# Moving a VectorE workload of a fused two-layer trunk to PSUM operands and to GpSimd

**Profile.** One profiled execution on the slowest core, in us unless ns is written; L12 is line 12 of the kernel. 1 busy time (PEld: TensorE's weight loads), 2 busy tenths in 40 slices (PEclk: granted clock), 3 DMA queues, 4 the chain that ended last, 5 costly groups with the idle time before them and its releaser, 6 DMA issues.

```text
span 2319.9 us, 83345 instructions; the slowest of 8 cores (2306.7 to 2319.9 us)
## 1 busy us (share of the span) xinstructions
PE 1810.9 (78%) x35232; PEld 1183.4 (51%) x35232; DVE 1409.0 (61%) x2232; ACT 1000.1 (43%) x1906; POOL 952.4 (41%) x926
## 2 busy tenths in 40 slices
PE   1589999787877588887758878667788858899665
PEld 0244444456765156777426667624577743344332
DVE  1576643168993458887255888534788844424565
ACT  2432220435654334565432556433366533445553
POOL 0333332266671336665134666322766523211220
PEclk9999999968997787798777899878698979999778
DMA  9456526002000000200000110000000036210202
GB/s 262 117 120 131 120 58 171 10 2 33 9 9 14 0 6 12 36 9 14 6 1 6 24 27 9 13 3 5 3 18 9 12 82 162 37 37 19 64 19 82
DMA packets 45719, 102.78 MB, mean 44 GB/s; under 512 B 4196, under 2 KB 16868, under 8 KB 43560
## 3 DMA queue, kind: packets, MB, share of 16 engines
q1 hardware_dynamic: 29064, 66.44, 9.0%
q0 software_dynamic: 16288, 31.00, 8.8%
HBM read 107.45 MB, written 20.97 MB: 55 GB/s over the span
## 4 chain that ended last, share of the span: by engine, by line
PE 58%; DVE 13%; issue 12%; ACT 8%; POOL 5%; DMA 3%; DVEq 0%; SPq 0%; ACTq 0%; POOLq 0%
PE ps L305 58%; DVE E L322 4%; POOL E L319 3%; DMA E<-ada 3%; DVE E L319 3%; POOL G L319 2%; DVE G L319 2%; ACT E L309 1%; ACT T L1023 1%; ACT E L310 1%; DVE G L322 1%; DVE FT L322 1%; DVE T L316 1%; POOL T L319 1%; DVE GST L1142 0%
## 5 line engine op out<-in xcount | busy, mean ns | idle before, releaser
L305 PE MATMUL ps<-E 64*64 64x64 bf16 (+1 forms) x18556 | 620.2, 210 | 168.8 <-issue 66.3
L305 PEld LDWEIGHTS ps<-E 64*64 64x64 bf16 x18556 | 538.2, 120 | 241.6 <-issue 224.0
L309 ACT ACTIVATE E<-ps 128x512 bf16<-128x512 f32 (+2 forms) x744 | 402.8, 568 | 413.6 <-PE ps L305 410.6
L305 PE MATMUL ps<-HT,E 128*128 128x512 bf16 (+1 forms) x1312 | 289.5, 383 | 24.0 <-ACT E L309 13.2
L319 DVE TENSOR_TENSOR E<-ps,CB 128x512 bf16<-128x512 f32 x336 | 226.6, 684 | 88.5 <-PE ps L305 87.9
L319 POOL TENSOR_TENSOR E<-E,ID 128x512 bf16<-128x512 bf16 x128 | 156.1, 1219 | 256.0 <-DVE E L319 236.6
L305 PE MATMUL ps<-G,E 64*64 64x64 bf16 (+2 forms) x3516 | 242.6, 213 | 14.7 <-issue 8.3
L305 PE MATMUL ps<-HT,G 128*128 128x512 bf16 x832 | 219.0, 420 | 16.4 <-ACT E L1001 16.4
L305 PEld LDWEIGHTS ps<-HT,E 128*128 128x128 bf16 (+1 forms) x1312 | 128.7, 99 | 182.5 <-issue 33.1
L305 PEld LDWEIGHTS ps<-G,E 64*64 64x64 bf16 (+1 forms) x3516 | 187.8, 119 | 43.4 <-issue 35.5
L319 POOL TENSOR_TENSOR E<-G,E 128x512 bf16<-128x512 bf16 (+1 forms) x80 | 97.6, 1220 | 172.9 <-ACT E L1034 92.4
(11 more groups left out here) (199 smaller groups left out, 3002.4 us busy)
## 6 DMA issues: line engine op xcount, KB each, us to landing
E<-ada SPq DMA_DIRECT2D x48, 512.0 KB, 6.1
G<-xT SPq DMA_DIRECT2D x8, 1024.0 KB, 21.8
E<-ewt POOLq DMA_DIRECT2D x32, 256.0 KB, 8.9
x<-G SPq DMA_DIRECT2D x32, 256.0 KB, 2.5
G<-ewt POOLq DMA_DIRECT2D x32, 256.0 KB, 4.8
E<-ewout POOLq DMA_DIRECT2D x2, 2048.0 KB, 18.1
o_wkv<-E SPq DMA_DIRECT2D x32, 128.0 KB, 1.8
G<-x SPq DMA_DIRECT2D x4, 1024.0 KB, 22.2
```

The costliest lines, as they stand in the source:

```text
L305: return pe.h.matmul(out, lhsT, rhs, start=start, stop=stop)
L309: return act.h.activation(out=out, in_=in_, func=ACT.Copy)
```

**Timings so far.**

| | before |
|---|---|
| time, median of 3 runs | 2334.94 us (2332.67 to 2393.77) |
| profiled execution, its own time | 2321.44 us |
| its span on the slowest core (0) | 2319.9 us |
| spans of the eight cores | 2306.7 to 2319.9 us |
| mean granted TensorE clock of the cores | 0.866 to 0.880 |
| busy over the span: PE, DVE, ACT, POOL | 78%, 61%, 43%, 41% |
| chain that ended last: PE, DVE, issue, ACT, POOL | 58%, 13%, 12%, 8%, 5% |
| groups of two-element factor operations (FT), VectorE | x128, 112.6 us busy, 918 ns each |
| the bonus products in 900 to 1080 us, TensorE (64x1, from RKB) | x384, 8.3 us busy |
| the even `sb` in 900 to 1080 us (E<-E,FT, 128x256), VectorE | x11, 803 ns each |
| start of the DVE operation on T<-T,G (once a round) | 999.78, then 1013.59 us |

**Computes.**

```python
w_raw = w0 + tanh(h @ w1) @ w2
decay = exp(-exp(-softplus(-w_raw) - 0.5))
iclr  = sigmoid(a0 + (h @ a1) @ a2)
kk    = heads(k * k_k) / max(norm, 1e-12)
k_mod = heads(k * (1.0 + (iclr - 1.0) * k_a))          # for each direction
def step(s, inp):
    s_kk = einsum('zbhvk,zbhk->zbhv', s, kk_t)
    s = s * w_t - s_kk[..., :, None] * (kk_t * a_t)[..., None, :] + v_t[..., :, None] * k_t[..., None, :]
    return s, einsum('zbhvk,zbhk->zbhv', s, r_t)
bonus = sum(r * k_mod * r_k, axis=(directions, channels)) * v
o_wkv = (groupnorm(o) * ln_w + ln_b + bonus) * silu(zw)
```

**Modification.** The second gate's tanh is written back into its PSUM bank, and VectorE reads it there for `gg` (now a `tensor_scalar` with two per-partition scalars) and for `b`. The product of kk with the exponential, `xb`, is made by GpSimd, and `b` is one operation for each half with one PSUM and one SBUF operand; the operation `b1` is gone. The decay factors `ff` go from VectorE to GpSimd as one product of 128x4. The new state `dd` goes to the second half of bank `CH1` (`DSP`) instead of SBUF; `sb`, `xs` and `out` read it from there, and the last two go from GpSimd to VectorE. The bonus becomes one product with two columns in place of two with one, VectorE sums them, and the two directions are kept apart until one GpSimd sum at the end of a head group. Some entries of the engines' lists change place, and the matmuls of `so` are split into `sv` and `oo` without being changed.

```diff
-        pool.h.tensor_copy(out=RKB[:, 0:8], in_=VEC[:, V_RK:V_RK + 8]).then_inc(*pool.tick('rk0'))
+        pool.h.tensor_copy(out=RKB[:, 0:16:2], in_=VEC[:, V_RK:V_RK + 8]).then_inc(*pool.tick('rk0'))
...
-        tt(pool, RKB[:, 8:16], VEC[:, V_RK:V_RK + 8], RKB[:, 0:8], ALU.subtract).then_inc(*pool.tick('rk'))
+        tt(pool, RKB[:, 1:16:2], VEC[:, V_RK:V_RK + 8], RKB[:, 0:16:2], ALU.subtract).then_inc(*pool.tick('rk'))
...
     def pe_ta(pe, c, m):
-        claim(pe, GA, ('act', 'ta', c, m))
+        claim(pe, GA, ('dve', 'bo', c, m))
...
-                    o = 4 * a + 2 * q + p
-                    for k in range(2):
-                        for h in range(2):
-                            x = mm(pe, PS[GB][hs(h), o:o + 1], PRB[hs(h), 2 * a + p, q * 64:(q + 1) * 64],
-                                   RKB[hs(h), 8 * k + 2 * c + p:8 * k + 2 * c + p + 1], k == 0, k == 1)
+                    o = 2 * (4 * a + 2 * q + p)
+                    jj = 2 * (2 * c + p)
+                    for h in range(2):
+                        x = mm(pe, PS[GB][hs(h), o:o + 2], PRB[hs(h), 2 * a + p, q * 64:(q + 1) * 64], RKB[hs(h), jj:jj + 2], True, True)
...
     def pe_scb(pe, c, i):
...
+        pe.wait_ge('pool', 'ao', c, i // 2)
...
     def pe_sck(pe, c, i):
+        pe.wait_ge('pool', 'ao', c, i // 2)
+        pe.wait_ge('pool', 'ro', c, i // 2)
...
     def pe_n0(pe, c, m):
+        pe.wait_ge('dve', 'bo', c, m)
+        pe.wait_ge('pool', 'ao', c, m)
...
-    def pe_so(pe, c, i):
+    def pe_sv(pe, c, i):
...
-        claim(pe, CH0, ('act', 'ob', c, i) if i < 16 else ('dve', 'ob', c, i))
-        claim(pe, CH1, ('dve', 'dd', c, m) if e else ('dve', 'xp', c, m))
+        pe.wait_ge('act', 'uu', c, i)
...
+        claim(pe, CH1, ('dve', 'xp', c, m) if e == 0 else ('dve', 'xs', c, m + 1) if m < 15 else ('dve', 'out', c, 7))
...
+    def pe_oo(pe, c, i):
+        m, e = i // 2, i % 2
+        claim(pe, CH0, ('act', 'ob', c, i) if i < 16 else ('dve', 'ob', c, i))
...
-        pe_ta(pe, c, m + 5) if T else None
...
-        pe_so(pe, c, 2 * m + 1) if S else None
+        pe_ta(pe, c, m + 5) if T else None
+        pe_sv(pe, c, 2 * m + 1) if S else None
+        pe_oo(pe, c, 2 * m + 1) if S else None
...
     def act_ta(act, c, m):
...
-        if m == 0:
-            act.wait_ge('pool', 'kkf', c, 7)
-        else:
-            act.wait_ge('dve', 'bo', c, m - 1)
-        act.h.activation(out=T512[1][:], in_=PS[GA][:], func=ACT.Tanh, scale=0.5).then_inc(*act.tick('ta', c, m))
+        act.h.activation(out=PS[GA][:], in_=PS[GA][:], func=ACT.Tanh, scale=0.5).then_inc(*act.tick('ta', c, m))
...
-    def dve_ff(dve, c, m):
...
-        dve.wait_ge('act', 'ebk', c, m)
-        dve.wait_ge('pool', 'ft0')
-        if m == 0 and c:
-            dve.wait_ge('pool', 'out', c - 1, 7)
-            dve.wait_ge('pool', 'xs', c - 1, 15)
-            dve.wait_ge('dve', 'sb', c - 1, 30)
-        a, b = 2 * pos_of(0, m), 2 * pos_of(1, m)
-        one = bass.AP(CF, C_ONE, [[NCF, 128], [0, 2]])
-        stt(dve, FT[:, 4 * m + 4:4 * m + 6], EAR[:, a:a + 2, 128], MSK[:, 4, 2 * m + 1:2 * m + 2], one, ALU.mult, ALU.mult).then_inc(*dve.tick('ff0', c, m))
-        stt(dve, FT[:, 4 * m + 2:4 * m + 4], EBK[:, b:b + 2, 128], MSK[:, 5, 31 - 2 * m:32 - 2 * m], one, ALU.mult, ALU.mult).then_inc(*dve.tick('ff', c, m))
-        if m % 2:
-            stt(dve, bass.AP(WLE, m // 2, [[16, 128], [8, 2]]), EAR[:, a:a + 2, 128], 1.0, one, ALU.mult, ALU.mult).then_inc(*dve.tick('wle', c, m // 2))
...
     def dve_gg(dve, c, m):
...
+            dve.wait_ge('pool', 'ko', c, m - 1)
...
-            stt(dve, q22(T512[2][:])[:, :, p, :], q22(T512[1][:])[:, :, p, :], HW[:, 32 + jj:33 + jj],
-                bass.AP(HW, 40 + jj, [[48, 128], [0, 2], [0, 128]]), ALU.mult, ALU.add).then_inc(*dve.tick('gg', c, m, p))
...
-    def dve_b1(dve, c, m):
-        dve.wait_ge('dve', 'gg', c, m, 1)
-        dve.wait_ge('pool', 'kkf', c, 7)
-        a2 = T512[1][:].rearrange("p (a k) -> p a k", a=2)
-        stt(dve, a2, a2, 1.0, KKp(m).rearrange("p a b t -> p a (b t)"), ALU.add, ALU.mult).then_inc(*dve.tick('b1', c, m))
+            ts2(dve, q22(T512[2][:])[:, :, p, :], q22(PS[GA][:])[:, :, p, :], HW[:, 32 + jj:33 + jj], HW[:, 40 + jj:41 + jj], ALU.mult, ALU.add).then_inc(*dve.tick('gg', c, m, p))
     def dve_b2(dve, c, m):
-        dve.wait_ge('dve', 'b1', c, m)
-        dve.wait_ge('act', 'ebk', c, m)
+        dve.wait_ge('act', 'ta', c, m)
+        dve.wait_ge('pool', 'xb', c, m)
...
-            z = a if m < 8 else 1 - a
-            stt(dve, opb4(m, 2)[:, a], q22(T512[1][:])[:, a], 1.0, EBK[:, 2 * a:2 * a + 2, 1 - z:129 - z], ALU.mult, ALU.mult).then_inc(
+            stt(dve, opb4(m, 2)[:, a], q22(PS[GA][:])[:, a], 1.0, q22(T512[1][:])[:, a], ALU.add, ALU.mult).then_inc(
...
     def dve_bon(dve, c, m):
...
-        b8 = bass.AP(LB, 128 + 4 * lo, [[256, 128], [4 * (hi - lo), 2], [1, 4]])
-        s8 = PS[GB][:, 0:8].rearrange("p (a k) -> p a k", a=2)
+        b8 = bass.AP(LB, (128 if m < 8 else 192) + 4 * lo, [[256, 128], [4 * (hi - lo), 2], [1, 4]])
...
-        if m < 8:
-            if m == 0 and c:
-                dve.wait_ge('pool', 'bv', c - 1, 3)
-            dve.h.tensor_copy(out=b8, in_=s8).then_inc(*dve.tick('bon', c, m))
-        else:
-            dve.wait_ge('dve', 'bon', c, 15 - m)
-            tt(dve, b8, b8, s8, ALU.add).then_inc(*dve.tick('bon', c, m))
+        if m == 0 and c:
+            dve.wait_ge('pool', 'bv', c - 1, 3)
+        dve.h.tensor_reduce(out=b8, in_=PS[GB][:, 0:16].rearrange("p (a k s) -> p a k s", a=2, k=4), axis=AX.X, op=ALU.add).then_inc(*dve.tick('bon', c, m))
     def fac(m):
-        return bass.AP(FT, 4 * m, [[132, 128], [2, 2], [1, 2], [0, 64]])
+        return bass.AP(FT, 2 * m, [[132, 128], [66, 2], [1, 2], [0, 64]])
...
+    DSP = PS[CH1][:, 256:512]
...
     def dve_sb(dve, c, i):
...
-            dve.wait_ge('pool', 'xs', c, m)
+            dve.wait_ge('dve', 'xs', c, m)
...
-            tt(dve, XS, XS, PS[CH1][:, 0:256], ALU.add).then_inc(*dve.tick('xp', c, m))
...
-        dve.wait_ge('dve', 'ff', c, m)
+        dve.wait_ge('pool', 'ff', c, m)
...
-        stt(dve, SB[0], u4(DS, 64), 1.0, bass.AP(FT, 4 * m, [[132, 128], [1, 4], [0, 64]]), ALU.mult, ALU.mult).then_inc(*dve.tick('sb', c, i))
+        tt(dve, z4(SB[0]), v4(DSP if i else DS), fac(m), ALU.mult).then_inc(*dve.tick('sb', c, i))
...
+    def dve_xs(dve, c, m):
...
+        dve.wait_ge('dve', 'dd', c, m - 1) if m else dve.wait_ge('dma', 'sw', c)
+        dve.wait_ge('pool', 'ff', c, m)
+        tt(dve, v4(XS), v4(DSP if m else DS), fac(m), ALU.mult).then_inc(*dve.tick('xs', c, m))
...
+    def dve_xp(dve, c, m):
+        dve.wait_ge('pe', 'ss', c, 2 * m)
+        dve.wait_ge('dve', 'sb', c, 2 * m + 1)
+        tt(dve, XS, XS, PS[CH1][:, 0:256], ALU.add).then_inc(*dve.tick('xp', c, m))
     def dve_dd(dve, c, m):
...
-        dve.wait_ge('dve', 'sb', c, 2 * m)
-        if m % 2 == 0 and m:
-            dve.wait_ge('pool', 'out', c, m // 2 - 1)
-        tt(dve, DS, XS, PS[CH1][:, 0:256], ALU.add).then_inc(*dve.tick('dd', c, m))
+        tt(dve, DSP, XS, PS[CH1][:, 0:256], ALU.add).then_inc(*dve.tick('dd', c, m))
...
+    def dve_out(dve, c, e):
+        dve.wait_ge('dve', 'dd', c, 2 * e + 1)
+        dve.wait_ge('pool', 'wle', c, e)
+        if e >= 2:
+            dve.wait_ge('dma', 'so', c, e - 2)
+        elif c:
+            dve.wait_ge('dma', 'so', c - 1, e + 6)
+        h3 = lambda ap: ap.rearrange("p (a v) -> p a v", a=2)
+        tt(dve, h3(OUT[e % 2][:, 0:128]), h3(DSP[:, 0:128]), bass.AP(WLE, e, [[16, 128], [8, 2], [0, 64]]), ALU.mult).then_inc(*dve.tick('out0', c, e))
+        dve.h.tensor_copy(out=OUT[e % 2][:, 128:256], in_=DSP[:, 128:256]).then_inc(*dve.tick('out', c, e))
...
     def dve_pair(dve, c, m):
...
-        if W:
-            dve_ff(dve, c, m + 4)
-            dve_gg(dve, c, m + 4)
-            dve_b1(dve, c, m + 4)
-        if N:
-            dve_scb(dve, c, 2 * m + 6)
-            dve_bon(dve, c, m + 3)
-            dve_scb(dve, c, 2 * m + 7)
+        dve_scb(dve, c, 2 * m + 6) if N else None
+        dve_gg(dve, c, m + 4) if W else None
+        dve_b2(dve, c, m + 4) if W else None
+        dve_bon(dve, c, m + 3) if N else None
+        dve_scb(dve, c, 2 * m + 7) if N else None
...
-        dve_b2(dve, c, m + 4) if W else None
-        if N:
-            dve_sck(dve, c, 2 * m + 6)
-            dve_sck(dve, c, 2 * m + 7)
+        dve_xp(dve, c, m) if S else None
+        dve_sck(dve, c, 2 * m + 6) if N else None
+        dve_sck(dve, c, 2 * m + 7) if N else None
...
-        if S:
-            dve_dd(dve, c, m)
-        if B:
-            dve_sb(dve, c, 2 * m + 2)
+        dve_dd(dve, c, m) if S else None
+        dve_sb(dve, c, 2 * m + 2) if B else None
+        dve_out(dve, c, m // 2) if S and m % 2 == 1 else None
+        dve_xs(dve, c, m + 1) if B else None
...
+            pool.wait_ge('dve', 'bon', c, 7)
...
```

(108 more changed lines are left out.)

**Forecast.** TensorE was taken to lead, with VectorE's lateness making most of its gaps. A round was to lose 1.1 us, over 84 rounds about 90 us: 2335 - 90 = 2245 us, 8 in 10 within 2190 to 2305.

**After the run.** The kernel now needs 1.7% more time.

The changed kernel is slower: 1.017 times the kernel before, 95% interval 1.013 to 1.021, 2369 to 2380 us where the kernel before takes 2333 to 2335.

A forecast was written before the change was run, and what follows sets the result against it.

The forecast's parts named there:

- the gate stays in PSUM: Second gate's tanh read from PSUM: VectorE's 128x256 operations take 0.42 us there; no time counted for a later bank release.
- VectorE was to fall from 13 to 8.5 us a round: VectorE's slow operations with two SBUF operands, 6.6 us a round, go; some 2.4 come back; about 4.5 us less.
- GpSimd was to stay near 10 us: GpSimd's round: gets xb, about 1.1 us, and a small factor product, gives up xs and out; stays near 10 us.
- Half of the bonus products: TensorE's bonus: half of its products go, about 0.35 us a round, leaving TensorE busy about 11.9 us.
- VectorE's lateness makes most of TensorE's gaps: Full rounds: TensorE leads, its gaps come mostly from a late VectorE, which stops being a limit at 8.5 us a round.
- 1.9 us as the most that it could lose: Full round of 13.8 us with TensorE busy about 11.9 after the change: 1.9 us is the most it can lose.
- The forecast of 1.1 us a round: Expected loss of a round, below 1.9 us because z0, u, state sum and copies still follow in turn; 84 rounds.
- The rival named in the prediction: GpSimd, later with xb, factors and nm, holds back b and next inverse; round grows 0.3 us, 2360 us; no separate chance.

**Why the prediction was wrong.**

The prediction was 2245 us, 90 us faster; the kernel came out 1.7% slower, outside the range.

**The main cause: TensorE waits for its own bank.** With the second gate left in PSUM, bank GA is TensorE's again only when VectorE has made b from it, and the first gate's products (th), which use the same bank, stand early in TensorE's fixed list. They wait 1.25 us on average in 50 of the 64 rounds (62.6 us in the recurrence of core 4), and all that stands behind them waits too. Four kernels show it. With th moved behind the even chunk's state sum and output the changed kernel fell from 1.017 to 1.000 of before. With the gate in SBUF again and the bank released by ScalarE, b made from two SBUF operands and nothing else undone, it fell to 0.997. The hold alone, put into the kernel before, made that 1.017. The change also moved the second gate's products (ta) in TensorE's list; putting them back in their old place left the changed kernel at 1.016, so that reordering is not the cause. The step that failed first is therefore the price of "the gate stays in PSUM": the prediction counted only VectorE's shorter operations and put at nothing, without a reason, the later release of the bank, although the diff states it in one line, the changed argument of `claim`.

**What was sized rightly.** VectorE was to fall from 13 to 8.5 us a round and fell from 12.7 to 9.0. GpSimd was to stay near 10 us and went from 9.6 to 9.2. Half of the bonus products are gone, at the same 167 to 169 ns each.

**The step that failed second: "VectorE's lateness makes most of TensorE's gaps".** It was read from a VectorE busy for 95% of a stretch. With VectorE 3.6 us lighter and the bank free (the gate in SBUF), TensorE's idle time in a round was 2.71 us where it had been 2.51. The chain of waits had said so: in 1000 to 1025 us "issue", time in which the engine waited for nothing that the profile shows, had 12.3% and VectorE's pieces together under 7%. By the lists, TensorE's gaps there lie between steps that follow each other (matmul, copy, matmul) in one fixed order, which a less busy VectorE does not bring closer; that is an argument and was not tested step by step. Nor was there too little to win: a round was taken as 13.8 us, from two starts of one operation, with 1.9 us as the most that it could lose, but the mean full round was 14.63 us, with TensorE idle for 2.51. The forecast of 1.1 us a round was to come out of these gaps; the best of the kernels that compute the whole result, the one with the gate in SBUF, took 0.51 us off a full round, 25 us in 48 rounds, and gave 17 of them back where the pipeline fills, between groups and before the first. So 0.3% was left, with an interval that touches none at all. Lightening VectorE alone in the kernel before, by 1.1 us a round, gave 0.8%, most of it outside the full rounds. In the changed kernel a filling stretch, from a group's first bonus to its fourth, got 2.4 us longer on core 4. The waits before th come to 5.2 us in such a stretch, so the hold can explain this too, but it was not isolated there.

**The rival named in the prediction** was GpSimd being late with xb, at 2360 us. The time came close to that, the mechanism did not. In one round of the changed kernel xb was made at 960.49 us and took 1.13 us, and VectorE began gg, the operation ahead of b, only at 962.82. VectorE had no idle time before the 120 halves of b of core 4 (the last number of their row):

```profile
L322 DVE SCALAR_TENSOR_TENSOR E<-ps,T 128x256 bf16<-128x256 f32 x120 | 44.8, 415 | 0.0
```

And the kernel before with the hold alone has no xb at all and is as slow.

**TensorE's clock adds to the bill.** Means over all rounds of cores 4 to 7 between the fourth and the last bonus of a group (160 to 176 rounds for each kernel), about the start of th:

| kernel | TensorE busy in the 1 us before th | clock in that 1 us | clock 1 to 2 us after the start | 2 to 3 us after |
|---|---|---|---|---|
| before | 0.85 | 0.92 | 0.76 | 0.76 |
| changed | 0.09 | 0.86 | 0.68 | 0.66 |
| changed, ta in its old place | 0.12 | 0.85 | 0.57 | 0.56 |
| changed, gate in SBUF | 0.77 | 0.92 | 0.87 | 0.87 |
| before, bank held until VectorE is done | 0.15 | 0.70 | 0.56 | 0.56 |

Where the wait before th is taken away, the clock after it stays higher, and where it is added the clock drops toward 0.5, its lower level of 1.2 GHz. The first matmul of th shows it in its own duration; it is the same matmul in all kernels (core 4, minimum, median and maximum ns), here before and then changed:

```profile
L305 PE MATMUL ps<-T,ONEB x64: 371/385/605, 466.6 to 1812.5; 2*128 2x512 bf16 x64
```

```profile
L305 PE MATMUL ps<-T,ONEB x64: 371/578/605, 471.4 to 1852.1; 2*128 2x512 bf16 x64
```

The median is 385 ns in the changed kernel with the gate in SBUF and 580 in the kernel before with the bank held. In that last kernel idle time grew by 0.40 us a round but the round by 0.89; the rest is TensorE busy for longer on the same matmuls. From the changed kernel to the one with the gate in SBUF the round fell by 1.12 us and the idle time by 0.35. Between the kernel before and the changed one it is less plain: the round grew by 0.61 us and the idle time by 0.55, with half of the bonus products gone at the same time. (Some of the idle time named "issue" may be lost matmul records, so these totals are less exact than the named waits.) The Trainium skill's page "TensorE: Matmul & The Clock Gate", section "HAM oscillation — how this bites in real kernels", tells how the waits between short bursts of matmuls make the clock fall again before each burst; there they are waits for DMA, and longer. The direction agrees with the rows here, where the waits are 1.25 and 2.2 us on average. That the clock after th is lower in each of the three kernels with the wait (0.56 to 0.68) than in both without it (0.76 and 0.87) is seen; that it is the wait itself and not the thinner work around it was not separated.

**What to carry to other kernels.**

When a result is left in PSUM for a slower reader, find who claims that bank next and where that stands in TensorE's list, and price the time from the old release to the new one as a wait of TensorE, unless the claim stands late enough in the list to find the bank free: here waits of about 1.25 us a time outweighed 3.7 us a round saved on VectorE. An engine that is busy for 95% of a stretch is no limit until the chain of waits names it; ask which of TensorE's gaps would close, one by one. And a gap of TensorE should be counted with the slower clock behind it: when the hold alone was put into the kernel before, 0.49 of the 0.89 us that a round grew by were matmuls that ran longer, not the gap.

**What the runs showed of the hardware that was not expected.**

A VectorE operation that writes 128x2 elements took from 207 to 3423 ns in the kernel before (median 701), and from 217 to 3442 in the form with a single tensor operand and a scalar. The same factors as one GpSimd operation took 196 to 209 ns. The two rows of the same core, in the kernel before and in the changed one:

```profile
L322 DVE SCALAR_TENSOR_TENSOR FT<-E,MSK,CF x128: 207/701/3423, 472.7 to 1826.0; 128x2 f32<-128x2 f32 x128
```

```profile
L319 POOL TENSOR_TENSOR FT<-E,MSK x64: 196/202/209, 483.1 to 1868.1; 128x4 f32<-128x4 f32 x64
```

What makes the operation long can be read from the ends. Of the 96 longest of the 128, 91 end within 40 ns after the end of a GpSimd instruction, and all 96 halves of b that took 850 ns or more in the kernel before end 277 to 286 ns after one. So nearly all of these operations end only when a GpSimd instruction is done. With a PSUM operand b is never long: 415 ns on average, beside 1104 before, with GpSimd as busy as ever. Made from two SBUF operands in the changed kernel's order it took 653 ns on average: 92 of 128 halves took 409 to 422 ns, and the other 36 end 280 to 285 ns after a GpSimd instruction. The Trainium skill's page "SBUF — State Buffer", section "🔬 SBUF: two separate sides", has GpSimd and VectorE take turns on a shared pair of ports, for a whole instruction at a time, where the VectorE operation has two SBUF inputs or uses a two-port mode. These rows agree with it. But the time saved this way was on an engine that TensorE hardly waited for.
